# Cosine angles and half of the shift additions made by GpSimd

## The edit

The reduction of the cosine's angles (ten operations on 128 x 2048) goes from VectorE, where it stood behind the x tiles, to GpSimd, where it stands behind its iotas and ahead of its first loads of w_mod. It has its own three temporary buffers. In the second normalisation, chunks 1, 3, 5 and 7 get their shift from GpSimd, chunks 0, 2, 4 and 6 from ScalarE as before.

```diff
     o.add("rope", dst="S", i=0)
+    o.add("cosine")
     for b in range(4):
         for t in range(3 * b, 3 * b + 3):
             loadx("S", t)
...
         for c in range(KC):
-            f, ff = o.tile("fset", 3, ("a_a2", (q, "h", c)))
+            f, ff = o.tile("fset", 3, ("g_a2" if c % 2 else "a_a2", (q, "h", c)))
             o.add("a2tm", c=c, f=f, ff=ff, **base)
...
             elif k == "rope":
-                act.wait_ge(sg["d_rope"], (s["i"], "x"))
-                ac(out=(ropeS if s["dst"] == "S" else ropeC)[:], in_=tmp_h[:], func=AF.Sin).then_inc(*sg["a_rope"].mark(s["i"]))
+                if s["i"]:
+                    act.wait_ge(sg["g_cos"], "x")
+                else:
+                    act.wait_ge(sg["d_rope"], (0, "x"))
+                ac(out=(ropeC if s["i"] else ropeS)[:], in_=(tmp_c if s["i"] else tmp_h)[:], func=AF.Sin).then_inc(*sg["a_rope"].mark(s["i"]))
...
-            elif k == "a2tm":
+            elif k == "a2tm" and s["c"] % 2 == 0:
...
-            elif k == "rope":
+            elif k == "rope" and s["i"] == 0:
...
-                dve.wait_ge(sg["a_a2"], (q0, "h", 7))
+                dve.wait_ge(sg["a_a2"], (q0, "h", 6))
+                dve.wait_ge(sg["g_a2"], (q0, "h", 7))
...
+            elif k == "cosine":
+                gc, shift = sg["g_cos"], float(np.pi / 2)
+                pool.wait_ge(sg["d_set"], "ang")
+                g.tensor_scalar(out=tmp_c2[:], in0=tmp_g[:], scalar1=shift, scalar2=1.0 / TWO_PI, op0=ALU.add, op1=ALU.mult).then_inc(*gc.mark(0))
+                pool.wait_ge(gc, 0)
+                g.tensor_copy(out=tmp_ic[:], in_=tmp_c2[:]).then_inc(*gc.mark(1))
+                pool.wait_ge(gc, 1)
+                g.tensor_copy(out=tmp_c2[:], in_=tmp_ic[:]).then_inc(*gc.mark(2))
+                pool.wait_ge(gc, 2)
+                g.tensor_scalar(out=tmp_c2[:], in0=tmp_c2[:], scalar1=-TWO_PI, scalar2=shift, op0=ALU.mult, op1=ALU.add).then_inc(*gc.mark(3))
+                pool.wait_ge(gc, 3)
+                g.tensor_tensor(out=tmp_c[:], in0=tmp_c2[:], in1=tmp_g[:], op=ALU.add).then_inc(*gc.mark(4))
+                for j, (op, edge, turn) in enumerate(((ALU.is_gt, PI, -TWO_PI), (ALU.is_lt, -PI, TWO_PI))):
+                    pool.wait_ge(gc, 4 + 2 * j)
+                    g.tensor_scalar(out=tmp_c2[:], in0=tmp_c[:], scalar1=edge, scalar2=turn, op0=op, op1=ALU.mult).then_inc(*gc.mark(5 + 2 * j))
+                    pool.wait_ge(gc, 5 + 2 * j)
+                    g.tensor_tensor(out=tmp_c[:], in0=tmp_c[:], in1=tmp_c2[:], op=ALU.add).then_inc(*gc.mark(6 + 2 * j))
+                pool.wait_ge(gc, 8)
+                g.tensor_scalar(out=tmp_c[:], in0=tmp_c[:], scalar1=PI, scalar2=-PI, op0=ALU.min, op1=ALU.max).then_inc(*gc.mark("x"))
...
+            elif k == "a2tm" and s["c"] % 2:
+                st, n, c = s["st"], s["n"], s["c"]
+                b = buf[(st.grp, st.L)]
+                pool.wait_ge(sg["d_a2"], (s["q"], "tm", c))
+                if st.S and s["xdep"] is None:
+                    pool.wait_ge(sg["p_up"], o.last_up[(st.grp, st.L, 0)])
+                g.tensor_scalar(out=b["h2"][:, c, s["col"]:s["col"] + n], in0=b["fF"][s["f"] % 3][:, 0:n], scalar1=modT[:, st.L, st.r, 24 + c:25 + c],
+                                scalar2=None, op0=ALU.add).then_inc(*sg["g_a2"].mark((s["q"], "h", c)))
```

More of the change, by code:

```diff
@@ L618 @@
         "d_set d_rope d_mod d_lx d_ck d_ada d_shift d_bias d_qk d_ko d_v d_vb d_ktb d_m d_f d_wo d_a2 d_up d_dn d_sx d_bar "
-        "g_set g_m g_ada g_qk g_vones g_split g_a2 g_z g_strip g_bar s_bar").split()
+        "g_set g_cos g_m g_ada g_qk g_vones g_split g_a2 g_z g_strip g_bar s_bar").split()
 DSIGS = "m_par m_cv m_ld m_x0 m_x1 m_x2 m_x3 m_c0 m_c1 m_r0 m_r1 m_r2 m_r3 m_kv0 m_kv1 m_kv2 m_kv3 m_kv4 m_kv5 m_kv6 m_kv7 m_st0 m_st1 m_st2 m_st3".split()
@@ L707, in program @@
     tmp_i2 = ar.alloc("tmp_i2", [128, 2048], I32)
+    tmp_c = ar.alloc("tmp_c", [128, 2048], F32)
+    tmp_c2 = ar.alloc("tmp_c2", [128, 2048], F32)
+    tmp_ic = ar.alloc("tmp_ic", [128, 2048], I32)
     stg = [ar.alloc("stg", [128, 128], F32) for _ in range(15)]
```

## The program it belongs to

```python
def rms_norm(x, gain=None):
    xf = x.astype(jnp.float32)
    y = xf * lax.rsqrt(jnp.mean(xf * xf, axis=-1, keepdims=True) + EPS)
...
def adaln(x, shift, scale):
    return rms_norm(x) * (1 + scale) + shift

def axial_rope(n_tokens):          # n_tokens = 2048
    ...
    ang = jnp.concatenate([rows[:, None] * inv, cols[:, None] * inv], axis=-1)
    return jnp.cos(ang), jnp.sin(ang)

def reference(...):
    cos, sin = axial_rope(x_sample.shape[1])
    for layer in range(2):
        mod_c = modulation(c_ctx[None, :], w_mod[layer], b_mod[layer])
        mod_s = modulation(c, w_mod[layer], b_mod[layer])
        hc, hs = adaln(xc, mod_c[0], mod_c[1]), adaln(xs, mod_s[0], mod_s[1])
        ...                          # mixer (attention, with rope for latent tokens)
        xc, xs = xc + mod_c[2] * out_c, xs + mod_s[2] * out_s
        xc = xc + mod_c[5] * conv_ffn(adaln(xc, mod_c[3], mod_c[4]), ...)
        xs = xs + mod_s[5] * conv_ffn(adaln(xs, mod_s[3], mod_s[4]), ...)
```

## Baseline

| | before |
|---|---|
| timed runs | median 3286.97 us of 3 (3151.7 to 3364.74) |
| profiled execution | 3142.65 us |
| its span (slowest core; cores 3121.2 to 3141.1) | 3141.1 us |
| TensorE matmul busy | 2745.1 us (87%) |
| VectorE busy | 1885.5 us (60%) |
| ScalarE busy | 1759.8 us (56%) |
| GpSimd busy | 883.3 us (28%) |
| chain that ended last | PE 47%, DVE 21%, issue 15%, ACT 11%, DMA 3%, POOL 1% |

### One profiled run, no edit

How to read it: one execution, slowest core, us unless ns; L and a number is a source line. 1 busy time by engine, 2 the same in 40 slices (tenths; PEclk the granted TensorE clock), 3 DMA queues, 4 the chain that set the end, 5 groups by cost and what they waited for, 6 DMA issues and landing times.

```text
span 3141.1 us, 55605 instructions; the slowest of 8 cores (3121.2 to 3141.1 us)
## 1 busy us (share of the span) xinstructions
PE 2745.1 (87%) x17821; PEld 1635.3 (52%) x17821; DVE 1885.5 (60%) x3530; ACT 1759.8 (56%) x2661; POOL 883.3 (28%) x955
## 2 busy tenths in 40 slices
PE   3588999989999988989989999997767998766999
PEld 3343333346666654434435666665334776344778
DVE  5564222269749825778867955943356872466882
ACT  1356999836526505789945644622455651665650
POOL 1222000015415424443323533520112442102440
PEclk9899999999999998999999999998888999888999
DMA  8503431116675564032224575574532567232555
GB/s 168 62 1 45 64 54 28 15 26 76 68 80 68 67 68 35 1 49 33 41 41 55 70 73 71 79 75 161 58 57 31 67 73 64 38 48 28 69 59 98
DMA packets 383139, 185.63 MB, mean 59 GB/s; under 512 B 192184, under 2 KB 376456, under 8 KB 382856
## 3 DMA queue, kind: packets, MB, share of 16 engines
q0 software_dynamic: 365056, 151.01, 40.8%
q1 hardware_dynamic: 17800, 31.06, 2.9%
HBM read 317.31 MB, written 15.73 MB: 106 GB/s over the span
## 4 chain that ended last, share of the span: by engine, by line
PE 47%; DVE 21%; issue 15%; ACT 11%; DMA 3%; POOL 1%; SPq 1%; DVEq 1%; ACTq 0%; POOLq 0%
PE psall L843 36%; DVE zt L1486 9%; ACT PT L1136 6%; PE psall L917 3%; PE psall L987 2%; PE psall L1005 2%; DVE rl L1420 2%; DVE rl L1436 2%; DVE zt L1488 2%; DVE QA L1441 1%; PE psall L929 1%; DMA xst<-xs 1%; PE psall L1023 1%; ACT h L1170 1%; PE psall L875 1%
## 5 line engine op out<-in xcount | busy, mean ns | idle before, releaser
L843 PE MATMUL psall<-h,ring 128*128 128x258 bf16 (+2 forms) x7040 | 966.0, 295 | 19.7 <-ACT h L1170 12.3
L843 PEld LDWEIGHTS psall<-h,ring 128*128 128x128 bf16 x7040 | 663.5, 97 | 322.5 <-issue 86.4
L1178 ACT ACTIVATE zt<-psall,cwT 128x341 f32<-128x341 f32 (+2 forms) x880 | 533.6, 606 | 379.5 <-POOL actT L1606 251.9
L1136 ACT ACTIVATE PT<-psall,negB 128x1536 bf16<-128x1536 f32 (+1 forms) x464 | 590.8, 1349 | 42.8 <-PE psall L987 34.3
L1488 DVE SCALAR_TENSOR_TENSOR zt<-psall,cwT,zt 128x341 f32<-128x341 f32 (+2 forms) x880 | 473.4, 538 | 95.0 <-DVE zt L1486 4.6
L1606 POOL TENSOR_TENSOR actT<-zt,zt 128x341 bf16<-128x341 f32 (+2 forms) x440 | 369.6, 840 | 513.4 <-ACT zt L1185 328.7
L1486 DVE SCALAR_TENSOR_TENSOR zt<-psall,cwT,zt 128x341 f32<-128x341 f32 (+2 forms) x880 | 466.1, 530 | 26.2 <-ACT zt L1178 25.2
L843 PE MATMUL psall<-actT,ring 128*128 128x341 bf16 (+2 forms) x3520 | 465.0, 294 | 1.5 <-POOL actT L1606 1.1
L843 PEld LDWEIGHTS psall<-actT,ring 128*128 128x128 bf16 x3520 | 342.7, 98 | 121.7 <-issue 3.5
L1005 PE MATMUL psall<-PT,VA 128*128 128x512 bf16 (+3 forms) x1440 | 333.8, 344 | 41.5 <-DVE QA L1441 22.9
L1492 DVE SCALAR_TENSOR_TENSOR xT<-psall,modT,xT 128x342 f32<-128x342 f32 (+1 forms) x160 | 85.9, 537 | 341.2 <-PE psall L843 341.2
(11 more groups left out here) (180 smaller groups left out, 2592.4 us busy)
## 6 DMA issues: line engine op xcount, KB each, us to landing
ring<-w_up POOLq DMA_DIRECT2D x132, 512.0 KB, 7.8
ring<-w_down POOLq DMA_DIRECT2D x48, 704.0 KB, 8.4
ring<-w_mod POOLq DMA_DIRECT2D x24, 1024.0 KB, 8.9
xst<-xs SPq DMA_DIRECT2D x16, 512.0 KB, 6.4
ys<-xst SPq DMA_DIRECT2D x16, 512.0 KB, 5.1
ring<-w_in_even POOLq DMA_DIRECT2D x4, 1024.0 KB, 17.1
ring<-w_in_odd POOLq DMA_DIRECT2D x32, 128.0 KB, 11.8
ring<-w_out_odd POOLq DMA_DIRECT2D x16, 256.0 KB, 6.3
```

The lines of the kernel that those rows point to most:

```text
L843: last = mm(out, lhsT=l, rhs=r, start=(i == 0), stop=(i == len(pairs) - 1))
L1136: ac(out=b["PT"][s["x"] % 4][:, lo:hi], in_=score_banks(st, s["p"], lo, hi), func=AF.Exp, bias=negB[:, st.L:st.L + 1], scale=0.125).then_i ...
L1178: ac(out=b["zt"][s["x"] % 7][:, 0:ln], in_=bank5(s["m"])[:, 1:1 + ln], func=AF.Identity, bias=cwT[:, st.L, 3, jc:jc + 1], scale=cwT[:, st. ...
```

## Forecast, written ahead of the run

The start's chain of waits was taken as the bound: 39 us lost to late w_mod loads, 16 won, net 23, additions -5 to +5. From the lowest timed run, 3151.7 us, it forecast 3172 us, range 3145 to 3300.

## Timing with the edit

The kernel now needs 0.87% more time.

The changed kernel is slower: the ratio of its undisturbed runs to those of the kernel before is 1.0087, 95% interval [1.0059, 1.0114], which is 27 us of the 3147.5 us that the kernel before took as the median of 11 runs. Of the other five, four took 3168.3 to 3170.0 us, 23 us more than the mean of the kernel before, and the fifth 3192.1 us.

A forecast was written before the change was run, and what follows sets the result against it.

The forecast's parts named there:

- the upper end of its range: Whole kernel: range 3145 to 3300 us around 3172 us; within 2% given 0.88, slower by over 2% 0.08.
- The w_mod loads would wait behind the cosine: Start, GpSimd's program order: loads issued at likely 68 us instead of 5.28; 39 us lost, 16 won, net loss 23.
- The cosine would take 29 to 43 us: Start, GpSimd: three additions at 5 us and seven operations at 2 to 4, after the angles finished at 28.73 us.
- Plus some time lost beside VectorE's sine: Start, GpSimd: an unsized addition to the cosine's 29 to 43 us, putting the w_mod loads at 58 to 80 us.
- The additions would move the time by -5 to +5 us: Second normalisation: GpSimd has 1.5 us per second factor, at about 1.2 us each; -5 to +5 us in all.
- The strongest way to a faster kernel: Start and additions: cosine in 25 us, w_mod transfers overlapping transposes, 16 us kept, 5 more from additions: 3130 us.
- its own 23 us: Start: the forecast net loss, 39 us lost by late w_mod loads against 16 us won from VectorE's path.

## Afterwards

### Why the prediction was right about the loss and wrong about the time

The main cause of the slower time is GpSimd's program order. The cosine stood ahead of the four w_mod loads, which went out at 68 us instead of 5; with nothing but these loads put ahead again the ratio to the kernel before fell from 1.0087 to 1.0018, 22 us, and the first stage ended at 103.5 us instead of 121.8 (103.4 in the kernel before). Two more parts were measured apart. The ten operations that were taken off VectorE's path were worth 16.4 us there, but VectorE and GpSimd, side by side, took turns: the sine took 41.6 us instead of 16.4, and the x copies waited for it. With the loads first and the cosine held until the sine was done, the kernel took 0.9968 of the time before, 16 us less than with the two side by side. And the shift additions on GpSimd add 6 us in the two pieces of work in the prompt group that nothing covers, seen on all eight cores of the kernel with only the additions moved; the ratio of that kernel's slowest cores, 1.0011 [0.9989, 1.0032], doesn't resolve it, the mean span of its cores (7 us longer) does.

The step of the prediction that failed is the upper end of its range, 3300 us. The rest of the forecast came close by errors that cancelled.

Point by point:

- *The w_mod loads would wait behind the cosine and go out at 58 to 80 us, likely 68, and cost the first stage 39 us against 16 won, net 23.* The mechanism was right: they went out at 67.9 to 68.9 us on the eight cores. The last x copy ended at 116.4 to 119.4 us where 123 was forecast, and the net loss of the stage was 18.4 us.
- *The cosine would take 29 to 43 us and begin at 28.7 us.* Both were off and cancelled, so that the 68 us was met by luck. It took 48 us (20.41 to 68.39 on core 1), because it ran beside the sine and because the two comparisons took 7.9 and 8.9 us (7.1 alone) where 2 to 4 were counted. It began 8 us earlier: with the w_mod loads out of the way, the small parameter loads that VectorE's first copies wait for came sooner, and the angles were finished at 20.2 us (28.6 with the loads put ahead again).
- *"Plus some time lost beside VectorE's sine"* gave a cost to GpSimd's side alone, and no number. On that side it was 9 us, 48 against 38.6 alone, which by the chain of waits the late loads carried in full (an estimate; no run separates it). The cost on VectorE's side was put at nothing: the sine ended at 62 us instead of 45. In the changed kernel this seems mostly hidden, as TensorE waited for w_mod anyway (no run shows how much of it); it becomes the next limit as soon as the loads are put first.
- *The additions would move the time by -5 to +5 us.* They cost about 6. The mis-sized term is one addition on GpSimd: 1.57 us at 512 columns against 1.2 counted, while VectorE makes two factors in 1.3 to 1.4 us (four in 2.72 us), not in 1.5; 0.93 us at 256 columns, where ScalarE had one ready every 0.40. And it is the prompt group that matters, whose tail TensorE doesn't cover; I had read the latent stage alone.
- *The strongest way to a faster kernel, a cosine in 25 us with the late w_mod hidden.* It took 48 us beside the sine and 38.6 alone, and nothing covered the 32 us of w_mod.
- *3172 us, range 3145 to 3300.* Five of the 11 runs took 3168.3 to 3192.1 us, so 3172 is close to them, in part by luck: the first stage lost 18.4 us where 23 were summed, and the additions 6 where the middle of the range was nothing. But the median of all 11 runs, 3390.2 us, lies above the range. This is the failed step. The prediction started from the lowest timed run of before and closed its range at 3300 us, though the three runs it had in hand had a median of 3287.0 us and went to 3364.7: their median and its own 23 us are already 3310. What the runs showed in its place: six of the 11 took 3390.2 to 3515.6 us, with granted clocks of 0.795 to 0.865 on the cores of the slower die or dies. What lowers the clock in those runs stays open.

The Trainium skill, "GPSIMD Engine Reference", section "Key points", says that GpSimd shares its SBUF interfaces with VectorE and contends with instructions in a 2-port mode or with two inputs from SBUF. The traces agree for both kinds: VectorE's casts went from 1.23 to 2.73 us and its operations with two tensors from 2.29 to as much as 6.40. The Trainium skill, "SBUF — State Buffer", section "A bandwidth-pool intuition that's wrong (but worth ruling out)", says that of GpSimd and a 2-port operation of VectorE one fully blocks. The traces agree: eight of the nine operations of the sine that ran beside the cosine ended 1.08 to 2.15 us after the operation of GpSimd beside them, which is less than they take alone (1.23 and 2.29 us), so they had stood until it was done. GpSimd's operations stood for VectorE's in the same way: its cast ended 1.74 us after VectorE's, with 1.89 alone. The one exception ended 0.45 us before the comparison beside it.

### What to carry to other kernels

Work given to an idle engine also goes into that engine's program order: before it is placed, look at what the engine issues next. Here four load issues of 3.7 us in all, which the busy time of GpSimd doesn't include, cost 22 us by going out late, and one line brought them back. And when two engines take turns, as VectorE and GpSimd did here, the relieving one should work at another time than the one it relieves: with the loads first in both kernels, the cosine moved to GpSimd gained the first stage nothing beside the sine and 15 us behind it.

### What the runs showed of the hardware

- A comparison with a constant, times a constant (float32, 128 x 2048), took GpSimd 7.12 us alone, an addition with a product by constants 1.89 us, a cast 1.89, a two-tensor addition 4.51. The same comparison takes VectorE 1.23 us, as its cast does, so the ratio between the two engines goes from 1.5 to 5.8 with the operation.
- Beside each other the two engines took turns operation by operation: GpSimd's ten took 48 us instead of 38.6, VectorE's ten 41.6 instead of 16.4. VectorE's last one, 1.23 us alone, took 7.93 us and ended 1.08 us after the comparison on GpSimd.
- The Trainium skill, "GPSIMD Engine Reference", section "Performance versus the Vector engine", gives 4497 ns for a two-tensor addition of 2048 float32 columns; 4.51 us in the trace agrees.
